# Two modulation tiles computed and loaded ahead of the last projection tile of a mixer

## The edit

In the order of loads and in TensorE's program, both tiles of `mod` group 3 come after ("evt", 3, 0), so ahead of ("evt", 3, 1), which had stood between them. The turn of that group on TensorE goes from the start of the scans into the third position block of ("evt", 3, 1); its copy on ScalarE goes ahead of the evictions of group 3, and its bias add on VectorE ahead of the scans. ("evo", 0, 1) is no longer put into slot 0 by hand, and the three buffers of the high parts are given out from another first one. The slots of the tiles from there on follow: ("evt", 3, 1) takes slot 2, held until then by ("evt", 2, 1), where it had taken slot 1, held by the first `mod` tile of group 2; the second `mod` tile of group 3 takes slot 1. The four output tiles "evo" take slots 3, 4, 0 and 1 in place of 0, 1, 2 and 3.

```diff
--- before.py
+++ after.py
@@ -235,7 +235,8 @@
     for n in range(4):
         for g in range(2):
             plan.append((("evt", n, g), dr["evt"][n, g], WS))
-            mod_tile(1, 2 * n + g)
+            for part in ((g,), (0, 1), ())[0 if n < 3 else 1 + g]:
+                mod_tile(1, 2 * n + part)
     for n, g in EVO:
         plan.append((("evo", n, g), dr["evo"][n, g], WS))
     ffn_tiles(4, dr["fu"][0], dr["fd"][0], 1)
@@ -255,7 +256,7 @@
 
 
 APART = {"ra1": 512, "ra2": 1024, "rw1": 1024, "rg1": 1024}
-HELD_OUT = {("evo", 0, 1): 0, ("rw2",): 3, ("rg2",): 3, ("rwo", 0, 0): 4}
+HELD_OUT = {("rw2",): 3, ("rg2",): 3, ("rwo", 0, 0): 4}
 HELD_OUT.update({("rkv", 1, j): i for j, i in enumerate((4, 0, 1, 4))})
 HELD_OUT.update({("rkv", 0, j): i for j, i in enumerate((0, 1, 4, 0))})
 HELD_OUT.update({("rkv", 2, j): i for j, i in enumerate((1, 2, 0, 1))})
@@ -356,7 +357,7 @@
         width = {key: w for key, _, w in plan}
         runs = split_runs([key for key, _, _ in plan])
         order = [key for run in runs for key in run if is_split(key)]
-        high_of = {key: (n + 2) % HIGHS for n, key in enumerate(order)}
+        high_of = {key: n % HIGHS for n, key in enumerate(order)}
         three_on = {run[n]: run[n + HIGHS] for run in runs for n in range(len(run) - HIGHS)}
         three_ago = {order[n + HIGHS]: order[n] for n in range(len(order) - HIGHS)}
 
@@ -2123,7 +2124,10 @@
                                      True, True, et_mm("gates") if a == 3 else None)
                         if n and g == 0 and tb == 2:
                             mod_turn_pe(T, 1, n - 1)
-                    mod_pe(T, 1, n, g)
+                        if (n, g, tb) == (3, 1, 2):
+                            mod_turn_pe(T, 1, 3)
+                    for part in ((g,), (0, 1), ())[0 if n < 3 else 1 + g]:
+                        mod_pe(T, 1, n, part)
             both(gla_pe(T), mlstm_pe(T))
             mlstm_values(T, 7)
             rows_in_pe(T)
@@ -2210,8 +2214,6 @@
         def mlstm_pe(T):
             te = T.eng
             for t in range(4):
-                if t == 0:
-                    mod_turn_pe(T, 1, 3)
                 for z in [x for x in TWO if t == x]:
                     T.bank(5, row_d[z, "b"])
                     te.wait_ge(*lsn_ok[1 + z])
@@ -2336,8 +2338,6 @@
         def mlstm_dve(D):
             ve = D.eng
             for t in range(4):
-                if t == 0:
-                    mod_dve(D, 1, 3)
                 for z in [x for x in TWO if t == x + 1]:
                     ve.wait_ge(*row_mm[z, "gc"])
                     D.copy(gc[:, 16 * z:16 * z + 16], bank(7)[:, 0:16], row_d((z, "gc")))
@@ -2744,6 +2744,7 @@
                     for i in LOGS:
                         x, a, b = log_parts(i)
                         A.act(a, b, ACT.Ln, lsn_a(i), bias=1.0)
+                    mod_act(A, 1, 3)
                 for tb in FOUR:
                     se.wait_ge(*(w_free["evt", n, 1] if tb == 3 else et_mm[n, tb]))
                     p = bank(row_bank(n, tb))
@@ -2756,7 +2757,8 @@
                         A.copy(GV[:, tb, :], p, then)
                     else:
                         A.act(MOG[:, tb, 512:1024], p, ACT.Silu, then)
-                mod_act(A, 1, n)
+                if n < 3:
+                    mod_act(A, 1, n)
                 split_on(split_act, A, ("evt", n, 1))
             A.act(small[:, 216:217], ident[:, 0:1], ACT.Exp)
             both(gla_act(A), mlstm_act(A))
@@ -2823,6 +2825,7 @@
                 x, a, b = log_parts(i)
                 ve.wait_ge(*lsn_a[i])
                 D.stt(x, x, 0.0, a, ALU.min, ALU.subtract, lsn_ok(i))
+            mod_dve(D, 1, 3)
             ve.wait_ge(*w_free["evt", 3, 1])
             both(gla_dve(D), mlstm_dve(D))
             rows_in_dve(D)
```

## The program it belongs to

```python
def second_block(x, c, ctx, c_ctx, w_mod, b_mod, ...):
    for layer in range(2):
        mod_l = split(silu(c) @ w_mod[layer] + b_mod[layer], 6)       # 1024 -> 6144
        mod_c = split(silu(c_ctx) @ w_mod[layer] + b_mod[layer], 6)
        hl = modulate(rmsnorm(xl, norm_g[layer, 0]), mod_l[0], mod_l[1])
        hc = modulate(rmsnorm(xc, norm_g[layer, 0]), mod_c[0], mod_c[1])
        yc, yl = even_mixer(hc, hl, ...) if layer == 0 else rwkv_mixer(hc, hl, ...)
        ...

def even_project(h, w_in, ...):
    mq, mk, mv, mo, mg, gq, gk, gv, gg, glr = split(h @ w_in, ...)
    la = log_sigmoid(einsum("blzr,zrc->zblc", glr, gla_w2) + gla_b) / 16
    ...
# even_mixer: project both streams, mlstm_scan and gla_scan in both directions,
# head norms, gates sigmoid(mo) and silu(gg), then @ w_out
```

## The kernel as it stood

| | |
|---|---|
| median of 3 runs | 2865.2 us (2861.02 to 2867.41) |
| profiled execution, its own time | 2867.41 us |
| its span in the profile | 2865.6 us |
| TensorE busy | 2681.2 us, 94% of the span |
| TensorE weight load busy | 2195.1 us, 77% |
| VectorE busy | 1760.4 us, 61% |
| ScalarE busy | 1347.1 us, 47% |
| granted TensorE clock, mean over the span | 0.974 |
| loads ring<-in_evt | 8 of 1 MB, issued 1229.2 to 1310.2 us |

### Profiler output for the unedited kernel

The page is one execution under the profiler, slowest core; times in us unless marked ns, Lnnn a source line. Parts: engine busy times, 40 slices in busy tenths (PEclk is TensorE's granted clock), DMA queues, the critical chain, the costliest instruction groups (busy, mean ns, idle before and its releaser), DMA issues.

```text
span 2865.6 us, 58680 instructions
## 1 busy us (share of the span) xinstructions
PE 2681.2 (94%) x24308; PEld 2195.1 (77%) x24308; DVE 1760.4 (61%) x2716; ACT 1347.1 (47%) x2152; POOL 109.4 (4%) x152
## 2 busy tenths in 40 slices
PE   8999999999999999999888999999998888888998
PEld 7887788888877888877666877777676776775986
DVE  6756557578465676423566777745675554565885
ACT  6645656466455665423343522334444444432333
POOL 0000000000000000000000000000001222220000
PEclk9999999999999999999898999999999999998999
DMA  6554435455544455344001333331120000003442
GB/s 258 186 190 165 162 133 191 177 191 184 184 158 148 156 191 176 148 184 154 2 2 41 131 147 147 132 110 58 74 94 2 4 4 25 4 4 119 169 152 105
DMA packets 49960, 348.32 MB, mean 122 GB/s; under 512 B 5536, under 2 KB 5536, under 8 KB 9504
## 3 DMA queue, kind: packets, MB, share of 16 engines
q1 hardware_dynamic: 49248, 342.45, 33.3%
q0 software_dynamic: 448, 2.11, 0.2%
HBM read 343.49 MB, written 1.05 MB: 120 GB/s over the span
## 4 chain that ended last, share of the span: by engine, by line
PE 78%; DVE 13%; ACT 4%; issue 3%; DMA 1%; DVEq 0%; ACTq 0%; POOL 0%; SPq 0%
PE psum L170 76%; DVE arena L98 3%; DVE ring_low L87 2%; PE psum L175 2%; DVE arena L87 2%; DVE wide L87 1%; ACT w_high L144 1%; DVE ring L87 1%; ACT wide L138 1%; DMA ring<-in_evt 1%; ACT arena L144 1%; ACT arena L140 0%; DVE wide L98 0%; DVE small L106 0%; DVE arena L94 0%
## 5 line engine op out<-in xcount | busy, mean ns | idle before, releaser
L170 PE MATMUL psum<-x_both,w_high 128*128 128x512 f32 (+1 forms) x2800 | 842.0, 372 | 9.4 <-DVE arena L87 7.8
L87 DVE TENSOR_TENSOR ring_low<-ring,w_high 128x2048 fp32r<-128x2048 f32 (+2 forms) x252 | 559.8, 2221 | 415.1 <-ACT w_high L144 400.4
L144 ACT ACTIVATE w_high<-ring 128x2048 fp32r<-128x2048 f32 (+2 forms) x252 | 469.1, 1861 | 517.6 <-PE psum L170 236.0
L170 PE MATMUL psum<-x_both,ring_low 128*128 128x256 f32 (+1 forms) x2104 | 603.1, 300 | 0.0
L170 PEld LDWEIGHTS psum<-x_both,w_high 128*128 128x128 f32 x2800 | 492.4, 188 | 105.8 <-issue 18.4
L170 PE MATMUL psum<-w_high,x_both 128*128 128x512 f32 (+1 forms) x1376 | 435.1, 393 | 10.3 <-issue 9.7
L170 PEld LDWEIGHTS psum<-x_both,ring_low 128*128 128x128 f32 x2104 | 397.0, 189 | 32.2 <-DVE x_both L98 0.9
L170 PEld LDWEIGHTS psum<-w_high,x_both 128*128 128x128 f32 x1376 | 261.1, 191 | 73.1 <-issue 19.9
L170 PE MATMUL psum<-ring_low,x_both 128*128 128x512 f32 (+1 forms) x688 | 267.6, 389 | 0.0
L144 ACT ACTIVATE arena<-psum 128x256 f32<-128x256 f32 (+1 forms) x341 | 148.4, 435 | 204.0 <-PE psum L170 176.8
L98 DVE SCALAR_TENSOR_TENSOR arena<-arena,prm 128x256 f32<-128x256 f32 x396 | 192.1, 485 | 14.2
(11 more groups left out here) (224 smaller groups left out, 3419.6 us busy)
## 6 DMA issues: line engine op xcount, KB each, us to landing
ring<-in_f_gu SPq DMA_DIRECT2D x88, 1024.0 KB, 4.8
ring<-in_w_mod SPq DMA_DIRECT2D x48, 1024.0 KB, 4.9
ring<-in_fu SPq DMA_DIRECT2D x44, 1024.0 KB, 4.9
ring<-in_f_dn SPq DMA_DIRECT2D x40, 1024.0 KB, 4.8
ring<-in_w_in SPq DMA_DIRECT2D x28, 1024.0 KB, 4.7
ring<-in_fd SPq DMA_DIRECT2D x20, 1024.0 KB, 4.9
ring<-in_rkvr SPq DMA_DIRECT2D x12, 1024.0 KB, 4.9
ring<-in_w_out SPq DMA_DIRECT2D x8, 1024.0 KB, 4.8
```

The lines of the kernel that those rows point to most:

```text
L87: self.done(self.eng.tensor_tensor(o, a, b, op), then)
L144: self.done(self.eng.activation(o, i, ACT.Copy, scale=scale), then)
L170: ins = self.eng.matmul(o, l, r, start=a, stop=z)
```

## Timing with the edit

Slower: a run takes 1.2% more time than it did.

The changed kernel takes 2898.61 us (median; 2890.48 to 2904.12) against 2865.54 us before (the median of 4 runs now, where the table of the kernel before has 3): a ratio of 1.0115, with a 95% interval of 1.0089 to 1.0142, so slower by about 33 us where 7 were forecast. Its profiled execution took 2893.65 us, with a span of 2891.9 us and a mean granted clock of 0.971.

What follows compares the result with a forecast made beforehand. The prediction took TensorE to set the end of the projection stage, with slack in splits and loads that the change removes. Its terms, +6 +2 -1, gave +7 us: 2872 us, range 2866 to 2878.

Steps and rivals of the forecast that it cites:

- the halt: Projection stage, gate product: a later load of ("evt", 3, 1) halts TensorE; ("evt", 3, 0) starts 5.5 to 6.5 us later.
- the clock: Behind the projection stage's halt: the granted clock is likely to fall, about 2 us lost.
- what leaves the start of the scans: Start of the scans: matmuls and turn done earlier at the same price; pairing tiles, earlier table load return about 1 us at most.
- The strongest way to the other side: Projection stage and scans' start: load under 5.3 us, clock stays up, shorter row chain; +3 to +4 us remain, 2869 us.

## Afterwards

### Why the prediction was wrong

**The main cause.** About two thirds of the loss lies in a stage that the prediction did not look at. The change takes out the entry that held one output tile in slot 0, and with that every later tile sits three slots on, through the whole feed-forward, up to the first key tiles of the RWKV mixer, whose slots are written down by number. There the pairs no longer fit: the first two key loads had followed the second and third of the last six down tiles out of their slots, and now followed the fourth and fifth. With nothing changed but that entry, the kernel took 2886.5 us against 2864.0, a ratio of 1.0075 (1.0054 to 1.0097), or +21.5 us by that ratio; with the entry alone put back into the changed kernel it took 2869.6, +6 us, which lies inside the forecast range of 2866 to 2878. The ratios less one, 0.75% and 0.21%, add up to 0.96%, within the interval of the whole change, 0.89% to 1.42%; of the whole change's 1.15%, the 0.19% that is left (5 us) is not told from noise.

**The step that failed.** The prediction's sum held terms of the projection stage and of the start of the scans only: +6 for the halt, +2 for the clock, -1 for what leaves the start of the scans. Everything behind that was put at nothing without a reason, and there the runs show +21.5 us. The sum takes the effect of the diff on the slots for one tile, the last projection tile, and no further. Two facts stand in the code: a rotation that goes on to the next tile with a number written down, and a load that can't go out before the tile in that slot is done. Neither needed a trace.

**The strongest way to the other side** was told as a smaller halt, 2869 us. That, too, stayed within the one stage; no way was told in which the time goes far above the range.

**The halt in the projection stage** was forecast as 5.5 to 6.5 us: the load of the last projection tile waits for a later slot, ScalarE's split waits for the load, and the eviction that the last quarter of the gate product needs stands behind the split. The mechanism came as told, and the size nearly so: TensorE stopped after 12 of 16 gate matmuls, for 4.7 us, and the next projection matmul came 6.7 us later than before (8.7 us by the times in the two traces, of which 2.0 had come before this point). The load was a little quicker than told, with the split 4.95 us behind the issue where 5.3 to 6.3 us were forecast; the rest of the 6.7 us is the gate product itself, which in its two parts took 1.99 and 2.07 us where it had taken 2.10 in one. From the release of the tile before to the row chain of the scans, the stretch is 42.0 us in place of 34.2, so 7.8 where the sum gave 7. With the entry put back, the timed loss is 6 us (0.03% to 0.4%).

**The clock** fell as told: 0.73 over the 9 us behind the halt, where it had been 1.00 before the change. 0.27 of 9 us is 2.4 us; 2 were forecast. The last four gate matmuls lie in these 9 us, so the 6.7 and the 2.4 us overlap and are not to be added up.

**What was to be given back**, up to 1 us, is 0.2 us: with the changed order but the loads and slots of before, the stretch from that release to the row chain is 34.0 us against 34.2 in the profiles, and the kernel took 2865.0 us against 2864.0, a ratio of 1.0007 (0.9988 to 1.0026). That TensorE does the moved work at the same price elsewhere was right.

**Both losses are one mechanism.** ScalarE waited in its program for a load, and behind that wait stood work that TensorE needed sooner than the loaded tile; VectorE, which waits for ScalarE's part of each split, had the same order. In the projection the evictions of the group of columns before the last stood behind the split; with the evictions ahead of it, and the load as late as ever, the kernel took 2862.9 us against 2864.0 (ratio 0.9986, 0.9968 to 1.0004). At the start of the RWKV mixer the last rows of the down product, its evictions and the norm stood behind the splits of the key tiles; with those splits put later in the kernel that has only the moved slots, and the loads still behind the same two later tiles, it took 2872.7 us against 2871.8 of the kernel before on the same chip (ratio 1.0006, 0.9986 to 1.0025). TensorE's halt in the last down tile was then 0.6 us in place of 5.3, and the one behind the down product 7.6 in place of 15.7. The Trainium skill, in "PSUM — Partial Sum Buffer", section "Engine vs sequencer instructions", says that ScalarE's queue is strictly first in, first out. The traces agree: ScalarE sat idle for 20.42 us ahead of the late split, and the evictions came right behind it. The Trainium skill's page "DMA: Bandwidth & Descriptors", section "Rules for kernel authors", has the remedy for loads, to issue early and to wait late. These two kernels did only the second half: in the projection no loss was left, and at the start of the RWKV mixer none that shows in the timed runs, though the profile keeps 6.4 us of it.

**What stays open.** The profiled execution of the changed kernel has 2.7 us more in the scans and 7 us less in the RWKV mixer than that of the kernel before. Only the turn and the bias add of one `mod` group left the scans, and no work moved in the RWKV mixer; the kernels with one part of the change or another take from 186.7 to 191.3 us for the first and from 592.0 to 602.3 us for the second, without order (see the end), so neither is put down to the change. What the clock adds to the 21 us at the end of the down product was not measured apart, and the changed kernel with both late loads mended by order was not run.

### What to carry to other kernels

When tiles rotate through slots by count and some later tiles have slots written down by number, an entry taken out or a tile put in moves every tile up to the next written number: list, for each load up to there, which tile it follows out of its slot, before and after, and look at the loads whose predecessor moved later. A late load is dear where an engine's program waits for it ahead of work that the busiest engine needs sooner; look at what stands behind the wait in that program, and put evictions ahead of it. Moving work from the start of one stage to the end of another on the same saturated engine is worth the idle time that it uncovers, here 0.2 us in the profiles and nothing that shows in the timed runs.

### What the runs showed of the hardware

The same RWKV instructions took quite different times from one profiled execution to another (each of another kernel, with this part unchanged), and the first long half of that scan goes broadly with the granted clock. It took 238.4 us at a clock of 1.00, 243.8 at 0.98 and 247.2 at 0.96: the changed order with the slots of before, the kernel before, and the changed kernel with the entry put back (stretch, its length, busy time of the engines, clock). The other four have 238.3, 242.0 and 244.3 us at 0.99 and 246.2 at 0.97, so the clock, to two places, does not give all of it.

```profile
2127.55:2365.91 238.36, 208.81 (x5254) 164.77 (x5252) 137.31 (x274) 102.62 (x250) 52.48 (x70) 1.00 0.04 12
```

```profile
2124.25:2368.03 243.78, 212.43 (x5254) 168.16 (x5252) 135.53 (x274) 102.61 (x250) 52.24 (x70) 0.98 0.04 12
```

```profile
2133.91:2381.11 247.20, 216.55 (x5254) 171.73 (x5252) 136.91 (x274) 102.63 (x250) 52.25 (x70) 0.96 0.03 12
```

The instruction counts are equal. A difference of a few us between two single profiles that lies in this scan says nothing of a change.
